# Second branch's values: three products of rounded high and low parts in place of one full-precision product

### Which function is being tuned?

```python
def diff_attention(q, k, v, lam):
    """q, k: (B,H,2,S,d); v: (B,H,S,2d); lam scalar. Dense bidirectional, swept over query blocks."""
    ...
    def block(qblk):
        s = jnp.einsum('bhtqd,bhtkd->bhtqk', qblk, k, preferred_element_type=jnp.float32) * scale
        p = jax.nn.softmax(s, axis=-1)
        w = p[:, :, 0] - lam * p[:, :, 1]
        return jnp.einsum('bhqk,bhke->bhqe', w.astype(v.dtype), v)
    ...
```

### Which lines change?

The weights of the second branch are copied from PSUM to an fp32r view of the same SBUF place (wt_high). VectorE subtracts that from the PSUM bank to get wt_low, once per block, and the bank's next transpose waits for it. The values are rounded by ScalarE (v_high) and their low part is taken by VectorE (v_low). TensorE then does 4 + 4 + 4 matmuls: v_high by wt_high, v_low by wt_high, v_high by wt_low. Room for the new buffers comes from a smaller DMA scratch area.

```diff
--- before.py
+++ after.py
@@ -179,7 +179,9 @@
         ident = sb("ident", [P, P])
         mean = sb("mean", [P, P], F32R)
 
-        big = sb("big", [P, KT, S])
+        with nc.sbuf_tensor("big", [P, KT, S], F32) as big:
+            pass
+        wt_high = sb("big_rounded", [P, KT, S], F32R)[:, 4:8, :]
         x, wt = big, big[:, 4:8, :]
         raw, rot = big[:, 0:2, :], big[:, 2:4, :]
         raw_b, rot_b = big[:, 4:6, :], big[:, 6:8, :]
@@ -223,6 +225,9 @@
         cmask = sb("cmask", [P, S])
         lmask = sb("lmask", [P, 2 * S - P])
         gmask = sb("gmask", [P, 2, P], U32)
+        wt_low = sb("wt_low", [P, QB, S], F32R)
+        v_high = sb("v_high", [P, QB, P], F32R)
+        v_low = sb("v_low", [P, QB, P], F32R)
 
         proj = [bank("proj0"), bank("proj1")]
         score = [bank("score0"), bank("score1")]
@@ -271,6 +276,7 @@
         kend_ready = sig("kend_ready", 1)
         exp_done = sig("exp_done", 16)
         wt_ready = sig("wt_ready", len(BY_PE), 1)
+        v_high_done = sig("v_high_done", 1)
         scaled = sig("scaled", len(VIA))
         sq_done = sig("sq_done", 2)
         sq_high_done = sig("sq_high_done", 2)
@@ -297,6 +303,8 @@
         state_ready = sig("state_ready", 1)
         max_ready = sig("max_ready", 16)
         w_ready = sig("w_ready", len(BY_PE))
+        wt_low_done = sig("wt_low_done", 4)
+        v_low_done = sig("v_low_done", 1)
         rs_ready = sig("rs_ready", len(VIA))
         turned_32 = sig("turned_32", len(VIA))
         y_read = sig("y_read", 3, 1)
@@ -810,7 +818,7 @@
                         act.wait_ge(*turn_done.at(G, BY_PE.index(u) + 1))
                         if u == 8:
                             act.wait_ge(*out_done.at(G, 3))
-                        part = wt[:, :, u * P:u * P + P] if u < 4 else paired(wt)[:, u % 4 // 2, :, u % 2 * P:u % 2 * P + P]
+                        part = wt_high[:, :, u * P:u * P + P] if u < 4 else paired(wt)[:, u % 4 // 2, :, u % 2 * P:u % 2 * P + P]
                         act.activation(part, turn[u % 2][:, :].rearrange("p (k q) -> p k q", k=QB),
                                        ACT.Copy).then_inc(wt_ready.sem, 1)
 
@@ -821,6 +829,8 @@
                         act.activation(probs[:, j % 4, :], probs[:, j % 4, :], ACT.Copy, scale=rs[:, j:j + 1]).then_inc(scaled.sem, 1)
 
                     tanh_gate(0, "ag")
+                    act.wait_ge(*out_done.at(G, 0))
+                    act.activation(v_high[:, :, :], v[:, :, P:2 * P], ACT.Copy).then_inc(v_high_done.sem, 1)
                     tanh_gate(1, "bg")
                     exp(0)
                     exp(1)
@@ -1070,6 +1080,8 @@
                     row_max(0)
                     row_max(1)
                     silu(1, "bg")
+                    dve.wait_ge(*v_high_done.at(G, 1))
+                    dve.tensor_tensor(v_low[:, :, :], v[:, :, P:2 * P], v_high[:, :, :].bitcast(F32), ALU.subtract).then_inc(v_low_done.sem, 1)
 
                     dve.wait_ge(*upd_done.at(G, 1))
                     f, b = slice(0, DK), slice(DK, P)
@@ -1131,12 +1143,19 @@
                             dve.wait_ge(*w_free(G, u))
                         dve.transpose(by_quarter(pair_buffer(VIA.index(u) // 2)[:, :, :], u % 2), probs[:, j % 4, :].rearrange("p (k c j) -> p k c j", k=QB, c=4)).then_inc(turned_32.sem, 1)
 
+                    def weights_low(u):
+                        dve.wait_ge(*wt_ready.at(G, u + 1))
+                        part = slice(u * P, u * P + P)
+                        dve.tensor_tensor(wt_low[:, :, part], turn[u % 2][:, :].rearrange("p (k q) -> p k q", k=QB), wt_high[:, :, part].bitcast(F32),
+                                          ALU.subtract).then_inc(wt_low_done.sem, 1)
+
                     dve.wait_ge(*b_parts.at(G, 1))
                     row_max(2)
                     row_max(3)
                     weights(0)
                     for u in range(1, 4):
                         weights(u)
+                        weights_low(u - 1)
                         if u == 1:
                             dve.wait_ge(*sq_done.at(G, 1))
                             dve.wait_ge(*sq_high_done.at(G, 1))
@@ -1146,6 +1165,7 @@
                         row_max(2 * u + 3)
                         if u == 1:
                             silu(2, "cg")
+                    weights_low(3)
                     inverse(4)
                     row_max(10)
                     turn_32(4)
@@ -1449,7 +1469,7 @@
                         turned = BY_PE.index(u)
                         pe.wait_ge(*w_ready.at(G, turned + 1))
                         if turned >= 2:
-                            pe.wait_ge(*wt_ready.at(G, turned - 1))
+                            pe.wait_ge(*(wt_low_done.at(G, turned - 1) if turned <= 5 else wt_ready.at(G, turned - 1)))
                         for k in range(QB):
                             part = w[:, u % 2, P * k:P * k + P] if u < 4 else probs[:, u % 4, P * k:P * k + P]
                             last = pe.transpose(turn[u % 2][:, P * k:P * k + P], part, ident[:, :])
@@ -1490,7 +1510,15 @@
                         turn_weights(u)
                     fill(3)
                     pe.wait_ge(*wt_ready.at(G, 4))
-                    values((obank[:, :], slice(P, 2 * P), [wt[:, k, :] for k in range(QB)]))
+                    pe.wait_ge(*v_low_done.at(G, 1))
+                    for k in range(QB):
+                        pe.matmul(obank[:, :], v_high[:, k, :], wt_high[:, k, :], start=(k == 0), stop=False)
+                    for k in range(QB):
+                        pe.matmul(obank[:, :], v_low[:, k, :], wt_high[:, k, :], start=False, stop=False)
+                    pe.wait_ge(*wt_low_done.at(G, 4))
+                    for k in range(QB):
+                        last = pe.matmul(obank[:, :], v_high[:, k, :], wt_low[:, k, :], start=False, stop=(k == QB - 1))
+                    last.then_inc(out_done.sem, 1)
                     scores(5)
                     fill(6)
                     pe.wait_ge(*y_read.at(G, 2))
@@ -1706,7 +1734,7 @@
         "gains": np.ascontiguousarray(np.concatenate([norm_g, final_norm_g[None]]).reshape((DEPTH + 1) * KT, P).T),
         "cos_t": cos, "sin_t": sin, "lmask_t": lmask, "cmask_t": cmask, "gmask_t": gmask, "ident_t": ident,
     }
-    nc = bacc.Bacc("TRN2", target_bir_lowering=False, num_devices=1, dynamic_dma_scratch_size=8192)
+    nc = bacc.Bacc("TRN2", target_bir_lowering=False, num_devices=1, dynamic_dma_scratch_size=1024)
     args = [nc.dram_tensor(n, a.shape, mybir.dt.from_np(a.dtype), kind="ExternalInput").ap() for n, a in arrays.items()]
     out = nc.dram_tensor("out_t", (P, KT, S), F32, kind="ExternalOutput").ap()
     gate_scratch = nc.dram_tensor("gate_scratch", (3 * KT, P, S), F32, kind="Internal").ap()
```

### What did one profiled run look like?

How to read it: one execution, slowest core, us unless ns; L and a number is a source line. 1 busy time by engine, 2 the same in 40 slices (tenths; PEclk the granted TensorE clock), 3 DMA queues, 4 the chain that set the end, 5 groups by cost and what they waited for, 6 DMA issues and landing times.

```text
span 1205.4 us, 17525 instructions
## 1 busy us (share of the span) xinstructions
PE 1192.3 (99%) x5768; PEld 975.9 (81%) x5768; DVE 695.8 (58%) x1078; ACT 443.1 (37%) x801; POOL 824.3 (68%) x597
## 2 busy tenths in 40 slices
PE   8999999999999999999999999999999999999997
PEld 6887888788878887788888878887888798878886
DVE  6786327633753375688658842574257434749853
ACT  6435423541454236100253463145314531450011
POOL 4787387738772977579749863875497549766791
PEclk9999999999999999999999999999999999999999
DMA  7334533443353336474244362526252614265722
GB/s 241 102 119 136 147 112 107 145 129 121 97 161 111 122 100 171 157 263 163 79 160 136 101 178 78 166 74 193 71 162 86 194 53 157 89 190 196 240 88 70
DMA packets 119950, 164.60 MB, mean 137 GB/s; under 512 B 73696, under 2 KB 77536, under 8 KB 119520
## 3 DMA queue, kind: packets, MB, share of 16 engines
q1 hardware_dynamic: 97104, 119.56, 31.8%
q10 hardware_dynamic: 22800, 44.46, 11.8%
HBM read 122.05 MB, written 25.17 MB: 122 GB/s over the span
## 4 chain that ended last, share of the span: by engine, by line
PE 97%; DVE 2%; DMA 0%; issue 0%; ACT 0%; POOLq 0%; POOL 0%; SPq 0%; DVEq 0%; ACTq 0%
PE proj L1281 57%; PE proj L1390 10%; PE score L1533 4%; PE turn L1533 4%; PE score L1445 2%; PE turn L1455 2%; PE mbank L1462 2%; PE score L1446 2%; PE obank L1462 2%; PE mbank L1533 2%; PE obank L1533 2%; PE proj L1299 1%; PE obank L1481 1%; PE score L1413 1%; PE turn L1425 1%; PE obank L1478 1%
## 5 line engine op out<-in xcount | busy, mean ns | idle before, releaser
L513 POOL TENSOR_TENSOR wl<-raw_w,wh 128x512 fp32r<-128x512 f32 x350 | 500.3, 1450 | 34.5 <-POOL wh L504 31.7
L1281 PE MATMUL proj<-hh,wh 128*128 128x512 f32 x1016 | 400.9, 395 | 0.5 <-DVE big L1216 0.5
L504 POOL TENSOR_SCALAR wh<-raw_w 128x1024 fp32r<-128x1024 f32 x176 | 214.7, 1220 | 269.3 <-issue 95.9
L1281 PE MATMUL proj<-hh,wl 128*128 128x512 f32 x1016 | 396.4, 390 | 0.0
L1281 PE MATMUL proj<-hl,wh 128*128 128x512 f32 x1016 | 395.9, 390 | 0.0
L1281 PEld LDWEIGHTS proj<-hh,wh 128*128 128x128 f32 x1016 | 190.8, 188 | 40.3 <-issue 1.3
L1281 PEld LDWEIGHTS proj<-hh,wl 128*128 128x128 f32 x1016 | 190.7, 188 | 40.4
L1281 PEld LDWEIGHTS proj<-hl,wh 128*128 128x128 f32 x1016 | 190.9, 188 | 38.3
L628 ACT ACTIVATE six<-big 128x512 f32<-128x512 f32 x23 | 14.4, 627 | 193.6 <-DVE big L1216 190.8
L1028 DVE TENSOR_TENSOR group<-big,group 128x512 f32<-128x512 f32 x24 | 37.5, 1613 | 71.8 <-ACT big L726 71.5
L1067 DVE CUSTOM_DVE_ANT_0 six<-score,lmask 128x512 f32<-128x512 f32 x64 | 42.6, 683 | 57.9 <-PE score L1446 57.8
(11 more groups left out here) (251 smaller groups left out, 1943.4 us busy)
## 6 DMA issues: line engine op xcount, KB each, us to landing
raw_w<-weights SPq DMA_DIRECT2D x174, 512.0 KB, 3.4
gate_scratch<-gstage ACTq DMA_DIRECT2D x48, 256.0 KB, 2.5
six<-gate_scratch ACTq DMA_DIRECT2D x16, 768.0 KB, 5.1
big<-big ACTq DMA_DIRECT2D x64, 128.0 KB, 3.7
yh<-yh ACTq DMA_DIRECT2D x64, 128.0 KB, 2.4
big<-turn_scratch SPq DMA_DIRECT2D x64, 128.0 KB, 3.2
turn_scratch<-w SPq DMA_DIRECT2D x8, 512.0 KB, 4.3
turn_scratch<-group SPq DMA_DIRECT2D x8, 512.0 KB, 3.3
```

The source lines that it names most:

```text
L504: pool.tensor_scalar(wh[:, slot, :, :], src, 1.0, 1.0, ALU.mult, ALU.mult).then_inc(pool_high.sem, 1)
L513: ins = pool.tensor_tensor(wl[:, slot, half, :], src[:, half, :], wh[:, slot, half, :].bitcast(F32), ALU.subtract)
L1281: last = pe.matmul(dst, a[:, slot, k, :], b[:, k, :], start=(k == 0 and a is wh and b is hh), stop=(k == KT - 1 and a is wl))
```

### How long did it take before?

| what | value |
|---|---|
| time, median of 3 runs | 1210.57 us (1210.53 to 1213.64) |
| the profiled execution | 1207.28 us, span 1205.4 us |
| TensorE (PE) busy | 1192.3 us, 99% |
| VectorE (DVE) busy | 695.8 us, 58% |
| ScalarE (ACT) busy | 443.1 us, 37% |
| GpSimd (POOL) busy | 824.3 us, 68% |
| chain that ended last | PE 97%, DVE 2%; PE line 1281 (split projections, 3 x 1016 matmuls) 57% |
| granted TensorE clock | 0.998 of full speed |

### What happened to the run time?

Change in run time: +2.0%.

The changed kernel takes 1234.87 us (median of 5 runs, 1233.5 to 1235.3) against 1210.53 us for the kernel before, 24.3 us more: a ratio of 1.0199, 95% interval 1.0184 to 1.0213. The forecast was slower, 1218 us, at most 1226.

The account below looks back on a forecast made before the run. TensorE, busy 99% of the span, was taken to bound the kernel. 1210.6 - 5.7 us saved + 15 us of waiting gave about 1220, set to 1218 us for less tight groups; range 1207 to 1226.

Parts of the forecast that it names:

- TensorE's own saving: Second branch's values on TensorE: twelve matmuls take 2.7 us against about 3.4 us for four full-precision products, 5.7 us saved in eight groups.
- the two places: TensorE's start on the states, 0.3 us of slack, and the exponential ending at 212.46 before the scores, no slack.
- The first wait for the exponentials: Scores wait as weights' low parts delay row maxima by about 1.9 us; part of 1.9 us of waiting a group.
- the 0.4 for the states: TensorE waits about 0.4 us a group for the states, behind the subtraction for the values' low part.
- the 0.25 for the first weights: TensorE waits about 0.25 us more a group for the first weights.
- the price of the values' subtraction, 0.69 us: VectorE's subtraction for the values' low part, ahead of the chain of states, priced like one of this shape: 0.69 us.
- 0.3 us of slack: Gap between the chain of states' last step, ending at 203.70, and TensorE taking the states up at 204.01.
- later delays should fall into slack: Delays in a group after those counted cost TensorE nothing; waiting stays 1.9 us a group, 15 us in eight.

### Why was the prediction right on the side and wrong on the size?

**The main cause.** The kernel became 24.3 us slower because TensorE, which sets its time, is made to wait for VectorE: in every group for the states, and in six groups of eight also for the exponentials behind VectorE's row maxima. With all five VectorE subtractions of a group left out and the twelve products kept, the kernel took 1203.2 us, 7 us less than before the change. So the subtractions cost 31.7 us in the full change. The one for the values' low part stands ahead of the chain of states: 12.8 us of waiting in eight groups. The four for the weights' low part stand ahead of row maxima, and so of exponentials and scores: 7.6 us more in the profiled run. In the profiles TensorE's idle time is 17.5 us above that of the kernel with the products alone (32.2 to 14.7), and its busy time 14.6 us above it (1201.3 to 1186.7), of which the lower clock explains most: 0.989 for 0.998 is about 11 us of the 1233.5. Some two thirds of the loss hang on the place and not on the work: with the same five subtractions a little later in VectorE's order the kernel took 1214.2 us (1208.6 to 1220.5 in nine executions), 11 us above the products alone.

**Right: TensorE's own saving.** Forecast as 0.7 us a group, 5.7 us in all, from the starts in the trace; measured as 7.0 us (interval 4.0 to 8.0). TensorE's busy time fell by 5.6 us, from 1192.3 to 1186.7, and in one group the twelve products took 2.72 us where the forecast had 2.7.

**Right: the two places.** The forecast named the states and the exponential that the scores wait for, and said that both have next to no slack. The profile after shows waits at just these. The first wait for the exponentials also came near its size: of the 1.9 us a group in the forecast, 1.25 us were left for it behind the 0.4 for the states and the 0.25 for the first weights, and it was 1.02 us in the group whose rows the forecast used.

**Wrong: the price of the values' subtraction, 0.69 us.** It was read off a subtraction of the same shape and type, but that one reads one operand from PSUM. The new one reads both from SBUF, and it took 1.73 to 2.44 us, because GpSimd was at work beside it in all eight groups, for at least 1.55 us of its time; in each of them it ended 0.54 to 0.56 us behind an operation of GpSimd. With 0.3 us of slack, the wait for the states came to 1.6 us a group instead of 0.4, 12.8 us in eight groups instead of 3.2. The four subtractions for the weights, which read one operand from PSUM, took 0.67 to 0.69 us, as forecast. Moved to where it starts just ahead of GpSimd's operation, the same instruction took 0.69 us. The Trainium skill has this in "SBUF — State Buffer", section "Who interferes with whom": VectorE instructions with two SBUF inputs contend with GpSimd instructions that read SBUF, and the order of issue decides who blocks. The trace of the kernel with this subtraction moved agrees: 2.89 us when it started 0.56 us behind GpSimd, 0.69 us when it started 0.11 us ahead. A row of the kernel before could have warned: its line 1028, the product of two SBUF tensors of this shape, takes 1.61 us on average:

```profile
L1028 DVE TENSOR_TENSOR group<-big,group 128x512 f32<-128x512 f32 x24 | 37.5, 1613 | 71.8 <-ACT big L726 71.5
```

**Wrong: "later delays should fall into slack".** The forecast counted no wait behind that first one. The second weights' subtraction holds the row maxima up again, and the next scores waited too: 0.67 us behind the 1.02 us in one group. With only the values' subtraction moved away from the states, both waits are 0.91 to 1.06 us in six groups of eight, and such waits make 16.2 us in the kernel.

**Left out: the clock.** The forecast had no term for it. After waits of 1.5 to 1.9 us for the states the granted clock fell from 1.00 to 0.50 in four groups of eight, for about 6.8 us in the third. "TensorE: Matmul & The Clock Gate" of the Trainium skill, section "What's actually happening", says that idleness gates the array's clock down and that it has two levels, 1.2 and 2.4 GHz; the trace shows 0.50 and 1.00. But a wait of 1.89 us that ended at 814.77 us was followed by no fall. Executions of one kernel also differ with the clock: with the weights' subtractions left out, 1221.2 us at a mean of 0.994 and 1232.1 us at 0.984.

**The causes don't add up.** Over the kernel with the products alone, the values' subtraction ahead of the states, without the weights' ones, costs 1224.6 - 1203.2 = 21.4 us. The weights' ones in place, with the values' one moved, cost 23.8 us, 3.1 us of it a wait in the two groups in which the moved one met GpSimd. Together they cost 31.7 us, not 45 (by the lowest run of each, 30 and not 38). The trace shows part of the reason. In the full change the four groups whose clock falls have no wait for the exponentials, or one of 0.58 or 0.39 us; the four others have two, of 1.02 to 1.05 and 0.61 to 0.67 us. That the slower TensorE gives VectorE time to catch up is a reading of this; no run isolates it. From one group's state products to the next's is 122.10 us (209.92 to 332.02, full clock, two waits for exponentials) and 122.51 us (332.02 to 454.53, half clock for a while). With the products alone a group takes 117.84 us. Without the weights' subtractions a group without a fall takes 120.19 us (208.90 to 329.09) and one with it up to 122.96 us (811.51 to 934.47): there no wait for exponentials is left that a fall could shorten, and it costs up to 2.8 us a group.

### What carries over to other kernels?

Where one engine is 99% busy, price an operation added on another engine by the slack of what is queued behind it, and follow that queue until it meets idle time. Read its duration from a row with the same operand memories and the same neighbours: a PSUM operand or an idle GpSimd can hide a factor of three. Where two causes delay the same engine, leaving one out can bring back less than it costs alone (here 10.3 and 7.9 us, where each alone costs 23.8 and 21.4), so test each alone and both together.

### What did the runs show of the hardware?

- The values' subtraction on VectorE took 0.69 us or up to 2.89 us, by whether it or GpSimd's SBUF operation started first. GpSimd paid in the other order: 2.85 us for its operation of line 384 on SBUF tensors, where its next one takes 2.36 us.
- A subtraction with one operand in PSUM was not held up: the first one for the weights took 0.69 us from 215.72, all of it within an operation of GpSimd (214.35 to 216.76).
- A wait of TensorE of less than 2 us can be followed by half the clock for several microseconds, or not: the one of 1.93 us in the third group of the changed kernel was, the one of 1.89 us in the sixth was not. What decides it, the runs don't show.
